# A mixture-of-experts step: within each pair of weight blocks, both high halves are multiplied before both low halves

### What is the reference?

```python
D_MODEL, N_EXPERTS, TOP_K = 1024, 8, 2
D_FF_EXPERT = 7 * D_MODEL // 2          # 3584

def swiglu(x, w_gu, w_down):
    gate, up = jnp.split(x @ w_gu, 2, axis=-1)
    return (jax.nn.silu(gate) * up) @ w_down

def moe_swiglu(x, w_router, w_gu, w_down):
    logits = (x @ w_router).astype(jnp.float32)
    top_v, top_i = lax.top_k(logits, TOP_K)
    gates = jax.nn.softmax(top_v, axis=-1)
    combine = jnp.einsum('...k,...ke->...e', gates, jax.nn.one_hot(top_i, N_EXPERTS, dtype=jnp.float32))
    y = jnp.zeros_like(x)
    for e in range(N_EXPERTS):
        y = y + swiglu(x, w_gu[e], w_down[e]) * combine[..., e:e + 1].astype(x.dtype)
    return y
```

### What does the change do?

In `gate_or_up` and in `down`, the loop over the two blocks of a pair is parted in two. The first loop waits for each block's high half and issues the products with it; the second waits for each block's low half, issues the products with that, and counts the block as used.

```diff
                     for kh in range(2):
                         n = MOE0 + unit_first(u) + 2 * w + kh
                         wh = high[:, n % SPLIT, :].rearrange("p (k f) -> p k f", k=4)
-                        wl = low[:, n % RAW, :].rearrange("p (k f) -> p k f", k=4)
                         pe.wait_ge(high_ready, done + (n + 1))
                         for k in range(4):
                             pe.matmul(out, xgh[:, 4 * kh + k, :], wh[:, k, :], start=kh + k == 0, stop=False)
                             pe.matmul(out, xgl[:, 4 * kh + k, :], wh[:, k, :], start=False, stop=False)
+                    for kh in range(2):
+                        n = MOE0 + unit_first(u) + 2 * w + kh
+                        wl = low[:, n % RAW, :].rearrange("p (k f) -> p k f", k=4)
                         pe.wait_ge(low_ready, done + (n + 1))
                         for k in range(4):
                             last = pe.matmul(out, xgh[:, 4 * kh + k, :], wl[:, k, :], start=False, stop=kh == 1 and k == 3)
                         last.then_inc(slot_used, 1)
...
                     for kh in range(2):
                         n = MOE0 + down_first(u) + kh
                         wh = high[:, n % SPLIT, :].rearrange("p (k f) -> p k f", k=2)
-                        wl = low[:, n % RAW, :].rearrange("p (k f) -> p k f", k=2)
                         pe.wait_ge(high_ready, done + (n + 1))
...
+                    for kh in range(2):
+                        n = MOE0 + down_first(u) + kh
+                        wl = low[:, n % RAW, :].rearrange("p (k f) -> p k f", k=2)
                         pe.wait_ge(low_ready, done + (n + 1))
```

### Where does the old version spend its time?

How to read it: one execution, slowest core, us unless ns; L and a number is a source line. 1 busy time by engine, 2 the same in 40 slices (tenths; PEclk the granted TensorE clock), 3 DMA queues, 4 the chain that set the end, 5 groups by cost and what they waited for, 6 DMA issues and landing times.

```text
span 1621.5 us, 23769 instructions
## 1 busy us (share of the span) xinstructions
PE 1566.9 (97%) x9020; PEld 1360.7 (84%) x9020; DVE 1289.1 (79%) x1301; ACT 1052.1 (65%) x964; POOL 100.6 (6%) x154
## 2 busy tenths in 40 slices
PE   8899999999999999999999999999999999999995
PEld 7789989999999997887887887887887887887873
DVE  5786545688546778889889889889889889889896
ACT  5984334676335455777777777777777777777772
POOL 3105000011000011000000000000000000003000
PEclk9999999999999999999999999999999999999998
DMA  9747605599546537999999999999999999999990
GB/s 274 231 132 260 243 2 157 167 291 311 182 159 196 171 126 293 382 366 360 384 365 359 382 365 359 382 364 361 381 364 361 382 366 356 384 369 353 392 394 31
DMA packets 227447, 476.68 MB, mean 294 GB/s; under 512 B 9692, under 2 KB 69100, under 8 KB 227081
## 3 DMA queue, kind: packets, MB, share of 16 engines
q1 hardware_dynamic: 216040, 435.66, 75.0%
q0 software_dynamic: 11344, 40.12, 7.6%
HBM read 449.74 MB, written 26.24 MB: 294 GB/s over the span
## 4 chain that ended last, share of the span: by engine, by line
PE 86%; ACT 6%; DVE 5%; issue 2%; DMA 1%; DVEq 0%; SPq 0%; ACTq 0%
PE bank L2055 13%; PE bank L2052 13%; PE bank L2051 13%; PE bank L2080 11%; PE bank L383 6%; PE bank L394 6%; PE bank L2086 6%; PE bank L384 5%; ACT high L345 2%; DVE low L350 2%; PE bank L1764 1%; PE bank L1785 1%; PE bank L2063 1%; PE bank L1935 1%; PE bank L1936 1%
## 5 line engine op out<-in xcount | busy, mean ns | idle before, releaser
L350 DVE TENSOR_TENSOR low<-raw,high 128x2048 fp32r<-128x2048 f32 x405 | 923.5, 2290 | 177.3 <-ACT high L345 176.8
L345 ACT ACTIVATE high<-raw 128x2048 fp32r<-128x2048 f32 x405 | 774.5, 1917 | 321.8 <-PE bank L2055 97.0
L2051 PE MATMUL bank<-high,xgh 128*128 128x512 f32 x896 | 358.8, 400 | 0.7 <-DVE xgl L1536 0.7
L2052 PE MATMUL bank<-high,xgl 128*128 128x512 f32 x896 | 355.2, 396 | 0.0
L2055 PE MATMUL bank<-low,xgh 128*128 128x512 f32 x896 | 245.8, 396 | 0.4 <-DVE low L350 0.4
L383 PE MATMUL bank<-xhb,high 128*128 128x266 f32 (+1 forms) x816 | 215.2, 296 | 2.6 <-ACT tail_nat L862 2.3
L384 PE MATMUL bank<-xlb,high 128*128 128x266 f32 (+1 forms) x816 | 209.3, 288 | 0.0
L2055 PEld LDWEIGHTS bank<-low,xgh 128*128 128x128 f32 x896 | 168.7, 188 | 42.0 <-DVE low L350 1.1
L2051 PEld LDWEIGHTS bank<-high,xgh 128*128 128x128 f32 x896 | 168.6, 188 | 39.1 <-issue 1.0
L2052 PEld LDWEIGHTS bank<-high,xgl 128*128 128x128 f32 x896 | 168.7, 188 | 38.7
L383 PEld LDWEIGHTS bank<-xhb,high 128*128 128x128 f32 x816 | 156.7, 192 | 4.1 <-ACT tail_nat L862 2.5
(11 more groups left out here) (406 smaller groups left out, 1570.0 us busy)
## 6 DMA issues: line engine op xcount, KB each, us to landing
raw<-in_moe_w_gu_dram SPq DMA_DIRECT2D x224, 1024.0 KB, 5.3
raw<-in_moe_w_down_dram SPq DMA_DIRECT2D x112, 1024.0 KB, 5.4
raw<-in_ffn_w_gu_dram SPq DMA_DIRECT2D x22, 1024.0 KB, 6.0
raw<-in_gdn_w_in_dram SPq DMA_DIRECT2D x16, 1024.0 KB, 11.0
tok<-zeros POOLq DMA_DIRECT2D x26, 512.0 KB, 18.2
raw<-in_sc_w_in_dram SPq DMA_DIRECT2D x12, 1024.0 KB, 5.2
raw<-in_ffn_w_down_dram SPq DMA_DIRECT2D x11, 1024.0 KB, 5.0
s<-in_state_gdn_S_dram POOLq DMA_DIRECT2D x8, 512.0 KB, 7.0
```

Of the source, the lines that this page charges most:

```text
L345: eng.activation(high[:, n % SPLIT, :], raw[:, n % RAW, :], ACT.Copy).then_inc(high_ready, 1)
L350: eng.tensor_tensor(low[:, n % RAW, :], raw[:, n % RAW, :], high[:, n % SPLIT, :].bitcast(F32), ALU.subtract).then_inc(low_ready, 1)
L2051: pe.matmul(out, xgh[:, 4 * kh + k, :], wh[:, k, :], start=kh + k == 0, stop=False)
L2052: pe.matmul(out, xgl[:, 4 * kh + k, :], wh[:, k, :], start=False, stop=False)
```

### What were the times without the change?

| | |
|---|---|
| time, median of 3 runs | 1626.78 us (1625.5 to 1627.61) |
| the profiled execution's own time | 1623.63 us |
| its span in the trace | 1621.5 us |
| granted TensorE clock, mean | 0.992 |
| busy, share of the span: TensorE | 97% |
| VectorE | 79% |
| ScalarE | 65% |
| chain that ended last, TensorE's share | 86% |
| of it the expert products' lines 2051, 2052, 2055 | 13% each |
| lines 2080, 2086 | 11%, 6% |

### What did the forecast say?

TensorE was taken to set the pace, with 9.2 us of idle time that adds up, waiting on `htl`. Eight experts' shifts of 1.8 us, about 14.5, on 1626.8 gave 1641.3 us; predicted 1641, between 1635 and 1649.

### What happened to the run time?

The edit cost 1.5% of the run time.

| | before | after |
|---|---|---|
| time, median of 3 runs | 1626.78 us | 1652.49 us (1647.73 to 1652.6) |
| ratio | | 1.0154, 95% interval 1.0139 to 1.0168 |
| profiled execution, own time | 1623.63 us | 1652.49 us |
| its span | 1621.5 us | 1650.4 us |
| granted TensorE clock, mean | 0.992 | 0.983 |

The kernel is slower by 25.7 us, by the medians. The two profiled spans lie further apart, 28.9 us, but 3.6 us of that was there before the first expert began (its first product starts at 618.60 us before and at 622.24 us after), in stages that the diff doesn't touch.

A forecast was written before the change was run, and what follows sets the result against it.

The forecast's parts named there:

- the steady run costs nothing: Steady run of pairs: next pair's second block ready at 6.73 us, wanted at 7.37, so the later release costs nothing.
- the late release goes through to TensorE at an expert's end: Expert's end: nothing from block 38's release to TensorE has slack, so all shifts by 1.8 us, eight experts about 14.5.
- the sum is that shift and nothing more: Whole kernel: 1626.8 us before plus about 14.5 us for eight experts makes 1641.3 us.
- a fall of the clock: TensorE: longer pauses might lower its clock, a possible further loss given no size or chance of its own.
- the release of block 38 is what starts the chain: Expert's end: block 38's release, ScalarE's split of block 41, VectorE's low half, `htl`, then TensorE, already waiting 1.08 us.
- the shift isn't won back in the next expert: Next expert: the rival had TensorE winning the shift back, time staying at 1627 us; within 0.2% was given 0.08.

### Why was the prediction right in its direction and mechanism, and wrong in its size?

The main cause of the 25.7 us is a longer wait of TensorE at each expert's end, with its price paid twice: about 14.5 us as idle time, and about 10 us because the granted clock of TensorE falls from its upper level (2.4 GHz) to its lower (1.2 GHz) behind six of the eight waits. With the new order in the one pair of blocks 38 and 39 of each expert alone, the kernel took 1651.34 us, all of the loss; with 20 small transposes put into the wait of the changed kernel, so that it pauses for 0.7 us instead of 2.9, it took 1641.21. The kernel before took 1625.42 beside these two.

- That the steady run costs nothing: right. The first block of a pair is released later (1.85 us by the forecast, 1.81 where it was measured, at an expert's end) and ScalarE waits longer, but TensorE's only wait for a high half in the changed kernel was 0.6 us, once, and it had none for a low half.
- That the late release goes through to TensorE at an expert's end, 1.8 us at each of eight: right. The split of block 41 on ScalarE came 1.81 us later, and behind it, at the distances of before, came its low half on VectorE, `htl` and TensorE: the wait for `htl` grew from 1.08 to 2.89 us, and the total from 9.2 to 24.0 us. VectorE takes its work in order: at the first expert's end `hth` was ready at 738.14 us, and `htl` stood behind that low half until 739.90. The Trainium skill, "TensorE: Matmul & The Clock Gate", section "Architectural detail: the array is 16× 32×32, not 1× 128×128", says the same of the queues of ScalarE and VectorE, that they are strictly first in, first out; the trace agrees.
- That the sum is that shift and nothing more, 1641 us: this is the step that failed. The prediction named a fall of the clock as a possible further loss but gave it no price, and the range ended at 1649 us, so that it had no room for six falls. A fall cost 1.6 us in the changed kernel: an expert took 125.66 us with one, 124.05 without. Six make 9.6 us, which the sum of 14.5 lacked; the last 0.9 us are two short waits in the last expert. That case could have had a sum of its own: a wait grown to 2.9 us on an engine that had never paused longer than 1.6 in this stage. The Trainium skill, "TensorE: Matmul & The Clock Gate", section "Part 1: The HAM clock gate", describes the two levels and that a busy engine is what keeps the upper one. The traces agree as far as they go: no fall behind the pauses of 1.1 and 1.6 us in the kernel before, a fall behind two of seven pauses of 2.4 us in the kernel with the gate and up pairs alone changed, behind five of seven of 2.9 us and the one of 3.4 us in the changed kernel, and none with the pause filled by transposes.
- That the release of block 38 is what starts the chain: right, but not all of it. With the gate and up pairs alone in the new order, and block 38 released as early as before, TensorE still waited 2.4 us and the kernel took 1643.18 us, because VectorE came late out of the up pair. The two causes don't add: with the pair of blocks 38 and 39 alone in the new order the wait was the full 2.9 us, and with the gate and up pairs alone 2.4.
- That the shift isn't won back in the next expert: right. Without a fall of the clock an expert took 124.05 us in the changed kernel and 122.24 in the kernel before, 1.81 more, which is the longer wait. With `htl` put ahead of the low half in the changed kernel, the wait for it went back to 10.2 us in all, but TensorE then waited 9.1 us at the next experts' starts, and the kernel took 1640.26 us. It is VectorE's whole row of work at an expert's end that starts 1.8 us late, and what stands last in it is waited for.

What stays open: why the clock fell behind the first wait and not behind the second of the same length (2.89 us each) in the changed kernel, and so how many falls a like change would bring elsewhere: that it was six of eight could not be read from the trace of before.

### What carries over to other kernels?

A change that keeps the count of products but releases buffers later is judged where the pipeline empties, at the end of a loop's turn, and not in its steady run: follow there what the release sets off, through each engine's queue, up to what the busiest engine waits for. When a wait of TensorE grows from one to three microseconds, price the clock as well as the idle time, as a second case with its own sum; here it added two thirds to the idle time's loss (9.6 us to 14.5). Moving one instruction up in a queue that is late as a whole moves the wait to the next one.

### What did the runs show of the hardware that was not expected?

The lower clock came behind pauses of 2.4 and 2.9 us in some ends of experts and not in others of the same kernel: two of seven at 2.4 us, five of seven at 2.9 us in the changed kernel and again five of seven with the new order in one pair alone, none at 1.1 to 1.7 us. The last expert's end, with its longer wait (2.9 or 3.4 us), had a fall in all three kernels. Each fall in the middle of the changed kernel cost 1.6 us, but one in the kernel with one pair changed cost 2.8; the products themselves ran at 0.43 us each instead of 0.23 while it lasted (742.60 to 743.46 in the changed kernel, two products in 0.86 us). Small transposes of the identity, whose results nobody uses, were enough to keep the clock up at all eight ends: they took 2.35 us of what was a pause of 2.9, and 0.7 us of idle time were left at seven of the ends, 1.1 at the last.
